# A two-layer hybrid decoder trunk: weight chunks loaded in one 1 MB transfer instead of two 512 KB halves

## The chip, the cores and the metric

The kernel runs on one core of a Trainium2 chip. The metric is device microseconds (us) of one execution; the time before is the median of three runs, 798.71 us (798.71 to 798.78).

## The reference

Two layers (DEPTH 2) over 256 tokens of width 1024, in float32. Each layer normalises x, multiplies it by one wide matrix `w_in`, cuts the columns into the inputs of four branches and four sets of gate logits, runs the branches, merges them under sigmoid gates, projects, adds, and then runs a squared-ReLU MLP of width 4096.

```python
h = rms_norm(x, g_pre_mix)
(a_u, a_v, b_q, b_k, b_v, c_b, c_c, c_x,
 d_cq, d_ckv, d_kr, gate_logits) = split_columns(h @ w_in)
out_a = chunked_sgu(gelu(a_u), gelu(a_v), ...)        # gated MLP over the sequence
out_b = moba_attention(rope(b_q), rope(b_k), b_v)     # attention, 4 heads
out_c = short_conv_mixer(c_b, c_c, c_x, c_w_conv)     # width-3 convolution
out_d = mla_attention(d_cq, d_ckv, d_kr, ...)         # latent attention, 4 heads
merged = sum_i sigmoid(gate_i) * (out_i @ w_branch[i])
x = x + rms_norm(merged @ w_out, g_post_mix)
h = rms_norm(x, g_pre_mlp)
y = square(relu(h @ w_mlp_in)) @ w_mlp_out
x = x + rms_norm(y, g_post_mlp)
```

## The kernel before

Every weight matrix is used once per layer, so the kernel is a stream of weights: 68 chunks per layer, each of 128 partitions by 2048 float32 (1 MB; chunks 4 to 7 have 704 instead of 2048). Precision is kept by splitting: ScalarE (ACT) casts a raw chunk to float32r, `w_hi` (L457), VectorE (DVE) subtracts to get the rest, `w_lo` (L740), and TensorE (PE) takes three products for each pair, hi·hi, hi·lo, lo·hi (L1190 to L1192, or the wide forms L1238 to L1253). `w_hi` and `w_lo` are rings of RING = 4 chunks.

In front of these rings stand RAW = 4 raw buffers of half a chunk (512 KB) each, side by side in one tensor `raw`. A chunk is loaded as two halves (`part_of` numbers them through a layer, 132 of them; chunks 4 to 7 are one part each), half q into buffer q % 4. Each buffer has its own semaphore `raw_landed`. SyncE (SP) issues all loads in program order: before half q it waits until DVE has subtracted half q - 4, the last reader of that buffer (`lo_ready`). ACT's cast of a half waits for that half's landing, and at a chunk's first half for PE to be done with the chunk four earlier (`chunk_used`).

The order on every engine is written out by hand. Chunks of a layer, in order: 0 to 3 (`w_in`, row-major parts, used for token tile t = 0 and then t = 1), 4 to 7 (the latents' columns), 8 to 11 (feature-major parts), 12 to 27 (gates), 28 to 31 (branch projections), 32 to 35 (`w_out`), 36 to 67 (the MLP, in and out alternating, 40 to 63 in a loop). The steps in which the prediction is interested put other work of ACT between casts, and ACT does its work in that order:

- At the turn to layer 1: cast chunk 2; cast the first half of chunk 3; two squares of x for token tile 1 (L470); cast the second half of chunk 3. POOL makes the inverse root mean square from the squares (L1145, L1148, L1150), DVE normalises with it (L756) and then subtracts the second half of chunk 3; PE transposes the normalised rows (L1202) in the middle of chunk 3.
- Chunks 8 to 12: cast 9; tanh and two copies (L532, L535); cast 10; copies and squares of the latents (L539, L544); cast 11; first half of 12; three scaled copies of the transposed latents (L549 to L551), for which PE waits after chunk 10 before it multiplies them (L1370); second half of 12. DVE between subtractions: GELU and layer norm (L853 to L872) before chunk 10's first half, the latents' scaling (L879) before its second half.
- MLP start: first half of 38; two squares; second half of 38; copy of the hidden rows of tile 0; evacuation of transposes; cast 39; cast 40; copy of the hidden rows of tile 1 (L671), which PE transposes (L1280) in the middle of chunk 38.

Small constants (14 loads, L406) and two gain vectors (L415, L416) are in SP's queue between the weight loads.

Of the kernel before, what the change touches and what calls it, by code (L numbers as in the profile page):

```python
# [21 lines left out]
def hybrid_trunk(nc: bass.Bass, x_in: bass.AP, g_pre_mix: bass.AP, w_in: bass.AP, a_ln_g: bass.AP,  # L22
# [39 lines left out]
    CHUNK = 2048  # L62
# [5 lines left out]
    RAW, RING = 4, 4  # L68
    ONE_LOAD = range(C_D, C_FEAT)
    HALVES = 2 * CHUNKS - len(ONE_LOAD)  # L70
# [4 lines left out]
    with ExitStack() as ctx:  # L75
        def sb(name, shape, dt=F32):
            return ctx.enter_context(nc.sbuf_tensor(name, shape, dt))[:]

        def sem(name):
            return ctx.enter_context(nc.semaphore(name))  # L80
# [4 lines left out]
        raw = sb("raw", [P, RAW, CHUNK // 2])  # L85
# [82 lines left out]
        raw_landed = [sem(f"raw_landed{s}") for s in range(RAW)]  # L168
        hi_ready = sem("hi_ready")
        lo_ready = sem("lo_ready")  # L170
# [131 lines left out]
        def shape_of(c):  # L302

            if c < C_D or C_GATE <= c < C_BRANCH:
                return 4, 512
            if c < C_FEAT:
                return 2, D_IN
            if c < C_BRANCH:
                return KT, 256
            if c < C_MLP:  # L310
                return 2, D
            return (KT, FFC) if c < C_IN2 or (c % 2 == 0 and c < CHUNKS - 3) else (2, D)

        def size_of(c):
            k, n = shape_of(c)
            return k * n

        def halves(c):

            return 1 if c in ONE_LOAD else 2  # L320

        def part_of(c, h):

            return 2 * c + h - len([n for n in ONE_LOAD if n < c])

        def view(buf, c):
            k, n = shape_of(c)
            return buf[:, c % RING, 0:k * n].rearrange("p (k n) -> p k n", k=k)

        def both(c):  # L330
            return view(w_hi, c), view(w_lo, c)

        def nth(l, per_layer, i):

            return l * per_layer + i + 1
# [18 lines left out]
        def apart(eng):  # L354

            eng.sem_inc(wait_passed, 1)
# [5 lines left out]
        def _(sp):  # L362
            def load(l, c, src, i=0):
                k, n = shape_of(c)
                m = k // halves(c)
                for h in range(halves(c)):
                    q = part_of(c, h)

                    sp.wait_ge(lo_ready, nth(l, HALVES, q + 8 * i) + 2 * RING - RAW)
                    if c == C_GATE - 1:  # L370
                        apart(sp)
                    dst = raw[:, q % RAW, 0:m * n].rearrange("p (k n) -> p k n", k=m)
                    sp.dma_start(dst, src[:, h * m:(h + 1) * m, :]).then_inc(raw_landed[q % RAW], 16)

            for h in range(2):
                sp.dma_start(x[:, 0, columns(h)], x_v[0, :, columns(h)]).then_inc(x_landed[h], 16)
# [1 line left out]
            for l in range(L):  # L378
# [3 lines left out]
                for c in range(C_D):  # L382
                    g, kh = c // 2, c % 2
                    col = COL_AV + 512 * g
                    load(l, c, w_in_v[l, :, 4 * kh:4 * kh + 4, col:col + 512])
                    if l == 0 and c == 0:
                        for h in range(2):
                            sp.dma_start(x[:, 1, columns(h)], x_v[1, :, columns(h)]).then_inc(x_landed[2 + h], 16)
# [18 lines left out]
                for c in range(C_D, C_FEAT):  # L407
                    k0 = 2 * (c - C_D)
                    load(l, c, w_in_v[l, :, k0:k0 + 2, COL_D:COL_D + D_IN])
                for c in range(C_FEAT, C_GATE):  # L410
                    col = COL_C + 256 * (c - C_FEAT) if c < C_GATE - 1 else 0
                    load(l, c, w_in_v[l, :, :, col:col + 256])
# [16 lines left out]
                with sp.Fori(0, PAIRS) as i:  # L429
                    for b in range(2):  # L430
                        c = C_LOOP + 2 * b
# [17 lines left out]
        def _(act):  # L449
            def split_half(l, c, h, i=0):  # L450

                q = part_of(c, h)
                act.wait_ge(raw_landed[q % RAW], 16 * (l * (HALVES // RAW) + i * (8 // RAW) + q // RAW + 1))
                if h == 0:
                    act.wait_ge(chunk_used, nth(l, CHUNKS, c + 4 * i))
                n = size_of(c) // halves(c)
                nc.scalar.copy(w_hi[:, c % RING, h * n:(h + 1) * n], raw[:, q % RAW, 0:n]).then_inc(hi_ready, 1)  # L457

            def split(l, c, i=0):
                for h in range(halves(c)):  # L460
                    split_half(l, c, h, i)
# [141 lines left out]
            for l in range(L):  # L603
                if l == 0:
                    split_half(l, 0, 0)
                    xT_evacuate(l, 0, 0)
                    split_half(l, 0, 1)
                    x_squares(l, 0, 1)
                    split(l, 1)
                    xT_evacuate(l, 0, 1)  # L610
                    split(l, 2)
                    split(l, 3)
                else:
                    split(l, 2)
                    split_half(l, 3, 0)
                    x_squares(l, 0, 1)
                    split_half(l, 3, 1)
                    xT_evacuate(l, 0, 1)
# [85 lines left out]
                with act.Fori(0, PAIRS) as i:  # L704
                    for b in range(2):
                        c = C_LOOP + 2 * b
# [917 lines left out]
```

## Time and profile before

| | |
|---|---|
| time, median of 3 runs | 798.71 us |
| the profiled execution's own time | 798.79 us |
| its span (first to last instruction) | 797.1 us |
| PE busy (matmul) | 788.2 us, 99% |
| DVE busy | 504.7 us, 63% |
| ACT busy | 401.8 us, 50% |
| weight loads | 256 of 512 KB and 8 of 352 KB; 144.31 MB read from HBM in all |
| issue to landing of a raw load | 3.2 / 4.4 / 7.6 us (least, median, most) |

A matmul is counted as busy from its start to its modelled end, and the next one starts before that, so PE's busy time says only that PE was hardly ever empty. The spaces between the starts of matmuls tell more. "Idle before" at an ACT or DVE instruction, with the releaser behind an arrow, is time in which that engine had nothing it could do.

### The profile page before, as it was taken

To read this page: it belongs to the slowest core of one execution; us is meant where nothing else is said; L and a number is where in the kernel's file an instruction comes from. 1 tells how busy PE (TensorE), PEld (TensorE's weight loads), DVE (VectorE), ACT (ScalarE), POOL (GpSimd) and SP (SyncE) were. 2 spreads that over 40 slices of the span, in tenths; PEclk is the share of its full clock that TensorE was granted. 3 is DMA by queue.
4 is the path that set the end of the run, shared out by engine and by line. 5 is a ranking of instruction groups with operands and counts; after the bars stand their busy time and mean duration, and the time that the engine had idled before them with its cause. 6 is when DMAs were issued, how large, how long until landed. Compare 5 with 4: busy or idle time off the path is not lost.

```text
span 797.1 us, 11170 instructions
## 1 busy us (share of the span) xinstructions
PE 788.2 (99%) x4158; PEld 666.8 (84%) x4158; DVE 504.7 (63%) x690; ACT 401.8 (50%) x611; POOL 57.2 (7%) x88
## 2 busy tenths in 40 slices
PE   8999999999999999999999999999999999999997
PEld 6898777888898888888889887878888988888885
DVE  5588555449777656556576866545687765655663
ACT  5564655444456454444455655555436645444441
POOL 2010000006110000000020100000242000000000
PEclk9999999999999999999999999999999999999999
DMA  7886455654467566666565954455644676666631
GB/s 243 236 262 216 130 159 159 188 185 156 132 196 232 182 189 182 205 190 212 179 186 180 292 163 128 152 179 177 204 136 142 196 223 188 186 200 194 186 121 53
DMA packets 85275, 145.87 MB, mean 183 GB/s; under 512 B 4821, under 2 KB 50277, under 8 KB 85238
## 3 DMA queue, kind: packets, MB, share of 16 engines
q1 hardware_dynamic: 85206, 145.33, 58.1%
q8 instruction: 24, 0.39, 0.2%
q14 instruction: 13, 0.11, 0.0%
q0 software_dynamic: 32, 0.05, 0.0%
HBM read 144.31 MB, written 1.05 MB: 182 GB/s over the span
## 4 chain that ended last, share of the span: by engine, by line
PE 99%; POOL 0%; DVE 0%; POOLq 0%; DVEq 0%; issue 0%; ACT 0%; ACTq 0%
PE banks L1190 24%; PE banks L1192 24%; PE banks L1191 24%; PE banks L1238 11%; PE banks L1239 5%; PE banks L1242 2%; PE banks L1250 1%; PE banks L1202 1%; PE banks L1311 1%; PE banks L1329 1%; PE banks L1273 1%; PE banks L1241 1%; PE banks L1303 1%; PE banks L1386 0%; PE banks L1210 0%; PE banks L1301 0%
## 5 line engine op out<-in xcount | busy, mean ns | idle before, releaser
L740 DVE TENSOR_TENSOR w_lo<-raw,w_hi 128x1024 fp32r<-128x1024 f32 (+1 forms) x264 | 316.2, 1226 | 124.9 <-ACT w_hi L457 124.3
L457 ACT CAST w_hi<-raw 128x1024 fp32r<-128x1024 f32 (+1 forms) x264 | 265.2, 1041 | 116.6 <-PE banks L1192 46.3
L1190 PE MATMUL banks<-w_hi,xT_both 128*128 128x512 f32 (+2 forms) x480 | 182.4, 380 | 0.0
L1192 PE MATMUL banks<-w_hi,xT_both 128*128 128x512 f32 (+2 forms) x480 | 178.2, 371 | 0.0
L1191 PE MATMUL banks<-w_lo,xT_both 128*128 128x512 f32 (+2 forms) x480 | 178.1, 371 | 0.0
L1238 PE MATMUL banks<-xT_both,w_hi 128*128 128x512 f32 x364 | 130.4, 397 | 0.0
L1190 PE MATMUL banks<-w_hi,brT_hi 128*128 128x512 f32 x320 | 125.0, 390 | 0.0
L1192 PE MATMUL banks<-w_hi,brT_lo 128*128 128x512 f32 x320 | 124.5, 389 | 0.0
L1191 PE MATMUL banks<-w_lo,brT_hi 128*128 128x512 f32 x320 | 124.5, 389 | 0.0
L1190 PEld LDWEIGHTS banks<-w_hi,xT_both 128*128 128x128 f32 x480 | 90.5, 188 | 18.0 <-issue 2.0
L1192 PEld LDWEIGHTS banks<-w_hi,xT_both 128*128 128x128 f32 x480 | 90.3, 188 | 15.5
L1191 PEld LDWEIGHTS banks<-w_lo,xT_both 128*128 128x128 f32 x480 | 90.5, 189 | 14.0
L1239 PE MATMUL banks<-xT_both,w_lo 128*128 128x256 f32 x364 | 102.1, 281 | 0.0
L1238 PEld LDWEIGHTS banks<-xT_both,w_hi 128*128 128x128 f32 x364 | 68.5, 188 | 15.1
L1192 PEld LDWEIGHTS banks<-w_hi,brT_lo 128*128 128x128 f32 x320 | 60.1, 188 | 12.8
L1191 PEld LDWEIGHTS banks<-w_lo,brT_hi 128*128 128x128 f32 x320 | 60.1, 188 | 12.6
L1239 PEld LDWEIGHTS banks<-xT_both,w_lo 128*128 128x128 f32 x364 | 68.7, 189 | 2.1
L1190 PEld LDWEIGHTS banks<-w_hi,brT_hi 128*128 128x128 f32 x320 | 60.1, 188 | 11.2
L693 ACT COPY rows<-banks 128x512 f32<-128x512 f32 x28 | 16.4, 587 | 89.0 <-PE banks L1192 87.1
L1070 DVE TENSOR_TENSOR rows<-banks,rows 128x512 f32<-128x512 f32 x28 | 19.4, 692 | 66.2 <-ACT rows L693 66.2
L1179 POOL TENSOR_TENSOR rows<-rows,gate_th 128x512 f32<-128x512 f32 x16 | 26.0, 1654 | 264.7 <-DVE gate_th L960 264.7
L1145 POOL TENSOR_TENSOR ms<-ss,norm_eps 128x1 f32<-128x1 f32 x16 | 9.5, 592 | 394.0 <-ACT rows L479 372.6
(184 smaller groups left out, 764.9 us busy)
## 6 DMA issues: line engine op xcount, KB each, us to landing
raw<-in_w_in_dram SPq DMA_DIRECT2D x96, 512.0 KB, 4.5
raw<-in_w_mlp_in_dram SPq DMA_DIRECT2D x64, 512.0 KB, 4.8
raw<-in_w_mlp_out_dram SPq DMA_DIRECT2D x64, 512.0 KB, 4.2
raw<-in_w_branch_dram SPq DMA_DIRECT2D x16, 512.0 KB, 4.1
raw<-in_w_out_dram SPq DMA_DIRECT2D x16, 512.0 KB, 3.8
raw<-in_w_in_dram SPq DMA_DIRECT2D x8, 352.0 KB, 4.6
x<-in_x_dram SPq DMA_DIRECT2D x4, 256.0 KB, 4.5
gain_pre<-in_g_pre_mlp_dram SPq DMA_DIRECT2D x2, 512.0 KB, 6.8
```

The lines of the kernel that those rows point to most:

```text
L457: nc.scalar.copy(w_hi[:, c % RING, h * n:(h + 1) * n], raw[:, q % RAW, 0:n]).then_inc(hi_ready, 1)
L693: nc.scalar.copy(hidden_part.rearrange("p (f n) -> p f n", f=2), psum[:, bank:bank + 2, S:2 * S]).then_inc(part_copied, 1)
L740: v.tensor_tensor(w_lo[:, c % RING, cut], raw[:, q % RAW, 0:n], w_hi[:, c % RING, cut].bitcast(F32), ALU.subtract).then_inc(lo_ready, 1)
L1070: v.tensor_tensor(hidden_relu[:, k % 2, :].rearrange("p (f n) -> p f n", f=2), psum[:, bank:bank + 2, 0:S], hidden_part.rearrange("p (f n) ...
L1145: g.tensor_tensor(ms[:, row, 0:1], ss[:, row, 0:1], norm_eps[:, 0:1], ALU.add).then_inc(ms_ready, 1)
L1179: g.tensor_tensor(merged[:, j, :], merged[:, j, :], gate_v[:, i, j, :], ALU.add).then_inc(unit_added, 1)
L1190: nc.tensor.matmul(dst, l_hi, r_hi, start=first, stop=False)
L1191: nc.tensor.matmul(dst, l_hi, r_lo, start=False, stop=False)
L1192: return nc.tensor.matmul(dst, l_lo, r_hi, start=False, stop=last)
L1238: nc.tensor.matmul(*wide, start=kt == 0, stop=False)
L1239: nc.tensor.matmul(*narrow, start=False, stop=False)
L1242: last = nc.tensor.matmul(*wide, start=False, stop=True)
```

## The change

Each chunk is loaded by one transfer into two neighbouring raw buffers (0 and 1, or 2 and 3), which are one stretch of the tensor `raw`. `loads_of` says how many transfers a chunk has: one, save chunks 0 and 1 of layer 0, which keep two. The transfer waits for `lo_ready` of the half that last read the second of the two buffers (`q_last`), and it raises the semaphore of the first buffer alone; both casts wait for that semaphore (`landed`). Casts, subtractions, matmuls and their order are as before.

```diff
+        def loads_of(l, c):
+            return 1 if c in ONE_LOAD or (l, c // 2) != (0, 0) else 2
+
+        def landed(l, c, q, i=0):
+            s = q % RAW if c in ONE_LOAD or loads_of(l, c) == 2 else q % RAW // 2 * 2
+            if s % 2 == 0:
+                return raw_landed[s], 16 * (l * (HALVES // RAW) + i * (8 // RAW) + q // RAW + 1)
+            return raw_landed[s], 16 * (1 if c not in ONE_LOAD else l + 2)
...
             def load(l, c, src, i=0):
                 k, n = shape_of(c)
-                m = k // halves(c)
-                for h in range(halves(c)):
+                parts = loads_of(l, c)
+                m = k // parts
+                for h in range(parts):
                     q = part_of(c, h)
-                    sp.wait_ge(lo_ready, nth(l, HALVES, q + 8 * i) + 2 * RING - RAW)
+                    q_last = q if parts == halves(c) else q + 1
+                    sp.wait_ge(lo_ready, nth(l, HALVES, q_last + 8 * i) + 2 * RING - RAW)
...
-                    dst = raw[:, q % RAW, 0:m * n].rearrange("p (k n) -> p k n", k=m)
-                    sp.dma_start(dst, src[:, h * m:(h + 1) * m, :]).then_inc(raw_landed[q % RAW], 16)
+                    dst = raw.rearrange("p s n -> p (s n)")[:, q % RAW * (CHUNK // 2):q % RAW * (CHUNK // 2) + m * n]
+                    sp.dma_start(dst.rearrange("p (k n) -> p k n", k=m), src[:, h * m:(h + 1) * m, :]
+                                 ).then_inc(landed(l, c, q)[0], 16)
...
             def split_half(l, c, h, i=0):
                 q = part_of(c, h)
-                act.wait_ge(raw_landed[q % RAW], 16 * (l * (HALVES // RAW) + i * (8 // RAW) + q // RAW + 1))
+                act.wait_ge(*landed(l, c, q, i))
                 if h == 0:
                     act.wait_ge(chunk_used, nth(l, CHUNKS, c + 4 * i))
```

SP at the turn from layer 0 to layer 1, before: the last three MLP chunks, two gains, chunks 0 to 3 and the first of the small constants.

```order
L373 DMA raw<-in_w_mlp_out_dram 128x1024 [waits lo_ready] x6
L439 DMA gain_post<-in_g_post_mlp_dram 128x1024 [waits y_scaled]
L381 DMA gain_pre<-in_g_pre_mix_dram 128x1024
L373 DMA raw<-in_w_in_dram 128x2x512 [waits lo_ready] x8
L406 DMA vec_rows<-in_c_w_conv_dram 6x128
```

The same place of SP in the change:

```order
L386 DMA raw<-in_w_mlp_out_dram 128x2x1024 [waits lo_ready] x3
L453 DMA gain_post<-in_g_post_mlp_dram 128x1024 [waits y_scaled]
L395 DMA gain_pre<-in_g_pre_mix_dram 128x1024
L386 DMA raw<-in_w_in_dram 128x4x512 [waits lo_ready] x4
L420 DMA vec_rows<-in_c_w_conv_dram 6x128
```

The eight loads of chunks 0 to 3 have become four of twice the rows, each behind one wait instead of two. Further on in SP's queue, chunks 4 to 7, chunks 8 to 11, the two gains and chunks 12 to 27, before:

```order
L373 DMA raw<-in_w_in_dram 128x2x352 [waits lo_ready] x4
L373 DMA raw<-in_w_in_dram 128x4x256 [waits lo_ready] x8
L415 DMA gain_pre<-in_g_pre_mlp_dram 128x1024 [waits xn_ready]
L416 DMA gain_post<-in_g_post_mix_dram 128x1024
L373 DMA raw<-in_w_in_dram 128x2x512 [waits lo_ready] x32
```

And in the change:

```order
L386 DMA raw<-in_w_in_dram 128x2x352 [waits lo_ready] x4
L386 DMA raw<-in_w_in_dram 128x8x256 [waits lo_ready] x4
L429 DMA gain_pre<-in_g_pre_mlp_dram 128x1024 [waits xn_ready]
L430 DMA gain_post<-in_g_post_mix_dram 128x1024
L386 DMA raw<-in_w_in_dram 128x4x512 [waits lo_ready] x16
```

Chunks 4 to 7 stay as they are; every other chunk has one issue where it had two. ACT at the start of the MLP, with the semaphores' numbers, before: the evacuation of the second tile's transposes, the casts of chunks 39 and 40, and the copy of the hidden rows.

```order
L486 CAST xT_both<-banks 128x4x128 [waits xT_psum] x2
L457 CAST w_hi<-raw 128x1024 [waits chunk_used,raw_landed2]
L457 CAST w_hi<-raw 128x1024 [waits raw_landed3]
L457 CAST w_hi<-raw 128x1024 [waits chunk_used,raw_landed0]
L457 CAST w_hi<-raw 128x1024 [waits raw_landed1]
L671 COPY proj<-banks 128x512 [waits chunk_used]
```

And in the change:

```order
L500 CAST xT_both<-banks 128x4x128 [waits xT_psum] x2
L471 CAST w_hi<-raw 128x1024 [waits chunk_used,raw_landed2]
L471 CAST w_hi<-raw 128x1024 [waits raw_landed2]
L471 CAST w_hi<-raw 128x1024 [waits chunk_used,raw_landed0]
L471 CAST w_hi<-raw 128x1024 [waits raw_landed0]
L685 COPY proj<-banks 128x512 [waits chunk_used]
```

Nothing has moved on ACT; the second cast of a chunk waits for the same semaphore as the first.

## Rows read from the trace of the kernel before

**Rows 1.** Page, part 1: busy time and share of each engine.

```profile
PE 788.2 (99%) x4158; PEld 666.8 (84%) x4158; DVE 504.7 (63%) x690; ACT 401.8 (50%) x611; POOL 57.2 (7%) x88
```

**Rows 2.** Waits: who for whom, us in total, times, longest.

```profile
ACT w_hi L457 <- PE banks L1242: 46.1, 24, 2.0
...
ACT w_hi L457 <- DMA raw<-in_w_in_dram: 21.4, 15, 4.3
...
PEld banks L1190 <- DVE w_lo L740: 0.8, 3, 0.3
```

**Rows 3.** Timeline, SP's issues: start, us, what (layer 0, then 1).

```profile
39.75 0.37 SPq L373 DMA_DIRECT2D raw<-in_w_in_dram  x1
...
56.52 0.37 SPq L373 DMA_DIRECT2D raw<-in_w_in_dram  x1
...
218.73 0.37 SPq L373 DMA_DIRECT2D raw<-in_w_mlp_in_dram  x1
...
232.08 0.39 SPq L373 DMA_DIRECT2D raw<-in_w_mlp_in_dram  x1
...
404.38 0.37 SPq L373 DMA_DIRECT2D raw<-in_w_in_dram  x1
...
430.90 0.37 SPq L373 DMA_DIRECT2D raw<-in_w_in_dram  x1
```

**Rows 4.** Timeline, ACT casts that a landing released: [idle before <-releaser].

```profile
43.56 1.05 ACT L457 CAST w_hi<-raw 128x1024 fp32r<-128x1024 f32 x1 [1.58 <-DMA raw<-in_w_in_dram]
...
62.65 1.05 ACT L457 CAST w_hi<-raw 128x1024 fp32r<-128x1024 f32 x1 [0.59 <-DMA raw<-in_w_in_dram]
...
235.74 1.05 ACT L457 CAST w_hi<-raw 128x1024 fp32r<-128x1024 f32 x1 [1.11 <-DMA raw<-in_w_mlp_in_dram]
```

**Rows 5.** Windows: PE, PEld, DVE, ACT, POOL busy, PEclk, DMA share, GB/s.

```profile
29.50:32.00 2.50, 2.50 (x13) 2.07 (x12) 0.90 (x2) 1.60 (x3) 0.00 (x0) 1.00 1.05 385
```

**Rows 6.** Timeline of the turn to layer 1: ACT, POOL, DVE, PE.

```profile
403.37 2.94 ACT L457 CAST w_hi<-raw 128x1024 fp32r<-128x1024 f32 x3
...
406.84 0.64 ACT L470 ACTIVATE rows<-x 128x512 f32<-128x512 f32 x1 [0.53 <-DVE x L779]
...
409.81 0.19 POOL L1148 TENSOR_TENSOR ms<-ms,ss 128x1 f32<-128x1 f32 x1
...
410.73 1.42 DVE L756 SCALAR_TENSOR_TENSOR rows<-x,rstd,gain_pre 128x512 f32<-128x512 f32 x2 [1.05 <-POOL rstd L1150]
...
413.33 0.50 PE L1190 MATMUL banks<-w_hi,xT_both 128*128 128x512 f32 x1
```

**Rows 7.** Timeline of chunks 9 to 12, layer 0; last row layer 1.

```profile
45.79 0.69 DVE L853 SCALAR_TENSOR_TENSOR av<-av_tmp,proj 128x512 f32<-128x512 f32 x1
...
50.87 1.22 DVE L740 TENSOR_TENSOR w_lo<-raw,w_hi 128x1024 fp32r<-128x1024 f32 x1
...
53.28 0.94 DVE L879 TENSOR_SCALAR gate_th<-gate_th,rstdD 128x192 f32<-128x192 f32 x4 [1.20 <-POOL rstdD L1172]
...
56.68 1.05 ACT L457 CAST w_hi<-raw 128x1024 fp32r<-128x1024 f32 x1 [3.48 <-DMA raw<-in_w_in_dram]
...
58.47 0.46 ACT L551 ACTIVATE qTD<-banks,vec_cols 64x256 f32<-64x256 f32 x1
...
63.29 0.49 PE L1370 MATMUL banks<-gate_th,qTD 128*128 128x384 f32 x1
...
452.92 0.49 PE L1370 MATMUL banks<-gate_th,qTD 128*128 128x384 f32 x1
```

**Rows 8.** Timeline of the MLP's start, layer 0: ACT, POOL, PE.

```profile
224.26 0.63 ACT L470 ACTIVATE rows<-x 128x512 f32<-128x512 f32 x1 [0.84 <-DVE x L779]
...
225.06 1.01 POOL L1145 TENSOR_TENSOR ms<-ss,norm_eps 128x1 f32<-128x1 f32 x1 [1.62 <-ACT rows L470]
...
236.69 0.58 ACT L671 COPY proj<-banks 128x512 f32<-128x512 f32 x1
...
238.53 0.27 PE L1280 MATMUL banks<-ident,proj 128*128 128x128 f32 x1
```

## The prediction

> **What bounds the kernel now.** I read the page's busy shares first: PE is busy 788.2 us of a span of 797.1 [rows 1]. Then the table of waits: PE waits for a subtraction (that is, for a weight chunk) three times, 0.8 us in all, while ACT waits for landings of `w_in` halves 15 times, 21.4 us, and for PE to leave a ring slot of an MLP chunk 24 times, 46.1 us [rows 2]. So loading is late here and there, but never late enough to reach PE. A change to the loads can hardly shorten this run; the question is where it makes PE wait. For that I went through the chunks in the timeline, SP's issue, ACT's cast and PE's first use beside each other, and looked where a cast starts at the moment its half lands.
>
> **What the change does to a chunk.** Per layer, 132 transfers become 68 (70 in layer 0). The bytes are the same, and nothing waited for SP's issues (0.37 us each [rows 3]), so the removed ones are worth nothing. What moves is this: the first half of a chunk used to be issued as soon as the first half of two chunks before was subtracted, and could be cast when it had landed. Now it is issued when the second half of two chunks before is subtracted, and it is ready only when the whole 1 MB has landed. The second half is issued when it was before, and is ready later by the time that the other half needs on the way. No half lands earlier, except through a queue that is less crowded.
>
> **The new price: the flight of 1 MB.** The trace has no such load. A half alone takes 39.75 to 43.56 = 3.8 us, and 232.08 to 235.74 = 3.7 us [rows 3, 4]. From below: a chunk that took no longer than a half, 3.7 us. From above: chunk 13's two halves, the first issued at 56.52, the second in at 62.65 beside other loads, 6.1 us [rows 3, 4]. In between: with several loads queued the DMA engines moved 385 GB/s at a share of 1.05, that is, full [rows 5], so a second 524,288 bytes add 1.4 us: 3.7 + 1.4 = 5.1 us, which I take. I call it F.
>
> The Trainium skill ("DMA: Bandwidth & Descriptors", Bandwidth) wants loads batched to at least 1 MB for 75% of peak or more, but its measured span for 1 MB, on another issue path, is 6.15 us. No row here has a 1 MB load; by that figure as an estimate the sum below would be the long rival's, about 15 us.
>
> **Where it is hidden.** In the gate chunks, the branch chunks and the MLP loop a landed half lies in its buffer until PE leaves a ring slot, and it is PE, not a landing, that releases ACT's casts [rows 2]; four chunks, split ahead of PE, hide what little comes late. So the price is to be looked for only where ACT waits for landings, and where ACT's next work in line is something that PE needs soon. Three places have that.
>
> *The turn to layer 1 (once).* Chunk 3 of layer 1 is now issued at 404.38, where its second half was issued [rows 3], and lands at 404.38 + 5.1 = 409.5. Its first cast stood at the end of three that took 2.94 us, started 0.95 apart, at 405.3 [rows 6]; it is 4.2 us late. Queued behind it on ACT are the two squares of x, on which POOL, DVE and PE wait in turn. From the landing: 0.95 to the first square; 1.3 for two squares of 0.64; 0.2 for the read behind them and the step to POOL; 0.9 from POOL's second add to DVE (409.81 to 410.73); 2.6 for two normalising steps, chunk 3's second subtraction and the step to PE (410.73 to 413.33) [rows 6]. That is 6.0, so PE gets there at 415.4 instead of 413.33: 2.1 us, or F - 3.0.
>
> *Chunks 9 to 12 (each layer).* Chunk 9 is issued at 39.75 in layer 0 and at 430.90 in layer 1 (the times of its second half [rows 3]), and lands F later. Both casts follow, then DVE's two subtractions, 3.4 us after the landing in all (a cast of 1.05, two times 1.22 [rows 4, 7], starts overlapping by 0.1); then GELU and layer norm up to chunk 10's first subtraction, 5.1 us (45.79 to 50.87), that subtraction 1.2, the latents' scaling 0.9, chunk 10's second subtraction 1.2 [rows 7]: 11.7 us with the overlaps. This subtraction frees the buffers for chunk 12, whose 1 MB takes another F. Its first cast stands on ACT ahead of the three scaled copies for which PE waits: 2.2 us from the cast's start to the end of the last copy (56.68 to 58.93 [rows 7]). Sum: 39.75 + 5.1 + 11.7 + 5.1 + 2.2 = 63.9, where PE went on at 63.29: 0.6 us. In layer 1: 430.90 + 24.1 = 455.0 against 452.92 [rows 7]: 2.1 us. Both grow by 2F.
>
> *The start of the MLP (each layer).* Chunk 40 is issued at 232.08 [rows 3] and lands at 237.2. Two casts (0.95 each) and the copy of the hidden rows (0.58 [rows 8]) end at 239.7; before, the copy ended at 237.27, and PE transposed from it at 238.53 [rows 8]. 1.15 us a layer, 2.3 us for both, or 2F - 7.9. Chunk 38, just before, is issued at 218.73 [rows 3] and lands at 223.8; its cast pushes the first square from 224.26 to 224.8. That square had idled 0.84 us waiting for DVE, and POOL's add behind it took 1.01 us [rows 8] although the same kind of add takes 0.19 [rows 6]; it can start later and end in the same place. Cost 0 to 0.5 us a layer; I take 0, since POOL's second add is only 0.1 late.
>
> The Trainium skill ("SBUF — State Buffer", SBUF: two separate sides) says that DVE and GpSimd share a port pair as an exclusive lock, so that one blocks fully. The long add fits that. Without such a lock the add would have been short before, and the 0.5 us would be paid: 1 us more in the sum.
>
> *The start.* Chunks 0 and 1 of layer 0 are loaded as before. Chunks 2 and 3 land later by the same F less a half's flight, but PE first does 24 matmuls of token tile 1 on chunks 0 and 1, and that hides it: 0; uncovered it would be up to 1.4 us.
>
> Sum: 2.1 + 0.6 + 2.1 + 2.3 = 7.1 us on the profiled execution's 798.79, so 805.9; the median of the runs is 0.1 below that execution, so 805.8 us. The terms add, since each is a stall of PE at another time, and what follows a stall is late with it.
>
> **Rivals.**
> 1. *A longer flight.* At 6.1 us, chunk 13's pair, the terms are 3.1 + 2.6 + 4.1 + 4.3 = 14.1 us, and chunk 38 adds up to 1: 813 to 814 us. For it: chunk 13 itself. Against: it had other loads beside it, and a queue that the change thins.
> 2. *A shorter flight.* At 4.4 us (a half and half a second one's time) the terms are 1.4 + 0 + 0.7 + 0.9 = 3.0 us: 801.7 us. For it: one issue instead of two, and a start-up paid once. Against: the bytes of the second half must still pass, at 385 GB/s.
> 3. *The ring hides it.* If PE's stock of split chunks decided, no stall would be seen, as none is now but 0.8 us [rows 2]. Then the change is worth 0 to 0.8 us, 798.7 to 799.5, which holds for F near 3.7. Against: in all three places the delay goes through ACT's order to something other than weights, of which there is no stock.
> 4. *Faster.* At the start PE's matmuls wait for chunks 0 and 1. Chunk 2 is now issued at its second half's time, so less is in flight while chunk 1 lands. If chunk 1 came earlier by that and its casts followed, PE would gain at most the 0.8 us that it waits for subtractions [rows 2], 798.0 us; it decides only if all three places above cost nothing. Against: ACT has squares of x to do in between, so an earlier landing is not an earlier cast.
>
> **How the numbers follow.** The forecast, F between 4.5 and 5.8 with the three places stalling, has 0.70 and a range of its own of 802.5 to 811.5; the long flight 0.10, the short flight 0.10, the ring 0.07, faster 0.03. A change under 0.2%, 1.6 us, cannot be told from none here. The forecast and both flights are slower by more: 0.90. The ring's case is the same: 0.07. Faster keeps 0.03, though its mechanism gives less than 0.2%. The range of 801.5 to 812 takes in the short flight and leaves out most of the long one, the ring and the faster case, 0.2 together.
>
> **What would show it right or wrong.** In the new profile: PE idle before L1190 at the turn, before the latents' products, and before the hidden rows' transposes, with about 2, 0.6 and 2, and 1.1 us; raw loads with some 5.1 us from issue to landing; more ACT idle behind landings of `w_in` than the 21.4 us now. Wrong would be: landings at 4 us or less, or PE stalls in the gate chunks or the MLP loop, of which I foresee none, or one of the three places without a stall because a chain that I took as serial runs beside it.

## The result, and the profile of the changed kernel

The changed kernel takes 810.61 us (median of four runs, 810.53 to 811.01), the kernel before 798.75 us (four runs, 798.71 to 800.70) beside it: a ratio of 1.0142, 95% interval 1.0127 to 1.0156. That is 11.9 us where the prediction had 7.1: the direction and the range hold, the size is too small. About 2 us of the 11.9 are not an effect of the change, as the section on the experiments shows; the change itself costs 9.7 to 10.7 us.

The page's busy times answer to [rows 1] and hardly move (PE has 4.6 us more):

```profile
PE 792.8 (98%) x4158; PEld 667.8 (83%) x4158; DVE 504.6 (62%) x690; ACT 401.0 (50%) x611; POOL 55.5 (7%) x88
```

The waits answer to [rows 2]. The view of waits for ACT (who for whom, us in total, times, longest):

```profile
ACT w_hi L471 <- DMA raw<-in_w_in_dram: 42.6, 15, 7.1
...
ACT w_hi L471 <- DMA raw<-in_w_mlp_in_dram: 25.6, 9, 5.5
```

and for PE:

```profile
PE banks L1294 <- ACT proj L685: 2.3, 2, 1.2
PE banks L1384 <- ACT qTD L565: 2.0, 2, 1.4
PE banks L1204 <- DVE w_lo L754: 1.7, 3, 1.0
PE banks L1371 <- DVE gate_th L893: 1.1, 1, 1.1
```

ACT waits as often for `w_in` as before and twice as long. PE's matmuls, which waited for nothing in the kernel before once its start was over, now wait 7.1 us for four things, and only one of them is a weight chunk (`w_lo`, 1.7 us); the others are the hidden rows' copy, the latents' copies and the latents' normalising, which ACT and DVE do late.

The loads in the page's list of DMA issues (KB each, median us from issue to landing):

```profile
raw<-in_w_in_dram SPq DMA_DIRECT2D x46, 1024.0 KB, 5.1
raw<-in_w_mlp_in_dram SPq DMA_DIRECT2D x32, 1024.0 KB, 5.4
raw<-in_w_mlp_out_dram SPq DMA_DIRECT2D x32, 1024.0 KB, 4.9
```

The flight of 1 MB is what was forecast. The turn to layer 1, in the timeline, beside [rows 3, 6] (SP's issue, ACT's cast and square, PE's next two stops):

```profile
408.91 0.37 SPq L386 DMA_DIRECT2D raw<-in_w_in_dram  x1
...
414.16 1.05 ACT L471 CAST w_hi<-raw 128x1024 fp32r<-128x1024 f32 x1 [4.26 <-DMA raw<-in_w_in_dram]
415.12 0.62 ACT L484 ACTIVATE rows<-x 128x512 f32<-128x512 f32 x1
...
416.62 0.47 PE L1204 MATMUL banks<-w_hi,xT_both 128*128 128x512 f32 x1 [0.96 <-DVE w_lo L754]
...
420.12 0.50 PE L1204 MATMUL banks<-w_hi,xT_both 128*128 128x512 f32 x1 [0.48 <-DVE w_lo L754]
```

Chunk 3 is issued at 408.91 and cast at 414.16, and the squares stand behind it, as foretold. Chunks 9 to 12 of layer 1, beside [rows 7], from chunk 9's issue to PE's latents' products:

```profile
437.69 0.37 SPq L386 DMA_DIRECT2D raw<-in_w_in_dram  x1
...
451.65 1.87 POOL L1186 TENSOR_TENSOR rstdD<-msD,minus_half 128x4 f32<-128x4 f32 x1
...
453.55 0.94 DVE L893 TENSOR_SCALAR gate_th<-gate_th,rstdD 128x192 f32<-128x192 f32 x4 [0.91 <-POOL rstdD L1186]
...
454.55 0.33 PE L1371 MATMUL banks<-ident,gate_th 128*128 128x128 f32 x1 [1.13 <-DVE gate_th L893]
...
455.65 0.38 SPq L386 DMA_DIRECT2D raw<-in_w_in_dram  x1
...
460.86 1.05 ACT L471 CAST w_hi<-raw 128x1024 fp32r<-128x1024 f32 x1 [7.11 <-DMA raw<-in_w_in_dram]
461.81 0.47 ACT L563 ACTIVATE qTD<-banks,vec_cols 128x256 f32<-128x256 f32 x1
...
463.05 0.59 PE L1384 MATMUL banks<-gate_th,qTD 128*128 128x384 f32 x1 [1.36 <-ACT qTD L565]
```

The chain of the prediction is there link by link, and one more: POOL's power of four columns (the latents' inverse root) begins while DVE subtracts a weight half and takes 1.87 us, and DVE sits idle 0.91 us for it. PE stops twice, before the latents' transposes and before their products. The start of the MLP in layer 0, beside [rows 8]:

```profile
235.13 0.39 SPq L386 DMA_DIRECT2D raw<-in_w_mlp_in_dram  x1
...
240.52 2.00 ACT L471 CAST w_hi<-raw 128x1024 fp32r<-128x1024 f32 x2 [5.54 <-DMA raw<-in_w_mlp_in_dram]
242.41 0.58 ACT L685 COPY proj<-banks 128x512 f32<-128x512 f32 x1
...
243.05 0.33 PE L1294 MATMUL banks<-ident,proj 128*128 128x128 f32 x1 [1.18 <-ACT proj L685]
```

One lateness was not foretold. At the very start four small products spread the gain row over the partitions. In the profile before, and then in the changed kernel's:

```profile
6.08 2.01 PE L1413 MATMUL banks<-gain_post,ones_row 1*128 1x512 f32 x4
```

```profile
6.09 3.77 PE L1427 MATMUL banks<-gain_post,ones_row 1*128 1x512 f32 x4
```

They begin at the same time, behind the same 16 transposes, and take 2.01 and 3.77 us.

To see what each place costs, each matmul on weights is compared with the same one of the kernel before; its lateness grows in steps at these places, and drifts by little more than 0.1 us elsewhere. Steps in us, by place (the second line is the forecast; the lines below it are the experiments of the next section):

| kernel | start | 9-12, layer 0 | MLP, layer 0 | turn | 9-12, layer 1 | MLP, layer 1 | at the end | without start |
|---|---|---|---|---|---|---|---|---|
| changed | 1.96 | 0.91 | 1.70 | 2.23 | 3.43 | 1.64 | 11.86 | 9.9 |
| forecast | 0 | 0.6 | 1.15 | 2.1 | 2.1 | 1.15 | 7.1 | 7.1 |
| after_again | -0.22 | 1.25 | 1.85 | 2.12 | 3.43 | 2.09 | 10.49 | 10.7 |
| late | 0.10 | 0 | 0.56 | 0.64 | 0.82 | 0.32 | 2.43 | 2.3 |
| joint | 1.99 | 0 | 0 | 0.89 | 0.28 | 0 | 3.23 | 1.2 |
| late_joint | -0.29 | 0.74 | 1.48 | 2.34 | 3.54 | 1.49 | 9.26 | 9.6 |
| reorder | 1.96 | 0 | 1.21 | 1.20 | 1.79 | 1.37 | 7.60 | 5.6 |
| halved_all | 1.96 | 0 | 0 | 0 | 0 | 0 | 2.00 | 0.0 |
| halved_912 | 2.00 | 0 | 1.90 | 2.11 | 0 | 1.84 | 7.82 | 5.8 |
| halved_mlp | 1.98 | 1.00 | 0 | 2.10 | 3.56 | 0 | 8.65 | 6.7 |
| squares_early | 1.96 | 0.73 | 1.82 | 2.23 | 2.58 | 1.77 | 11.06 | 9.1 |
| reorder_more | 0.05 | 0 | 0.16 | 1.13 | 0.81 | 0.45 | 2.58 | 2.5 |

### The profile page after: what moved, and what is told of

It reads as the page before. It is cut to its first block, busy times and chain, and to the rows that moved or that the text cites. A ratio compares the mean times of both kernels' runs of the same rounds, so it can differ in the third digit from the quotient of the medians.

```text
span 808.9 us, 10898 instructions
## 1 busy us (share of the span) xinstructions
PE 792.8 (98%) x4158; PEld 667.8 (83%) x4158; DVE 504.6 (62%) x690; ACT 401.0 (50%) x611; POOL 55.5 (7%) x88
## 3 DMA queue, kind: packets, MB, share of 16 engines
HBM read 144.31 MB, written 1.05 MB: 180 GB/s over the span
## 4 chain that ended last, share of the span: by engine, by line
PE 86%; DMA 5%; DVE 4%; ACT 2%; POOL 1%; issue 1%; POOLq 0%; DVEq 0%; ACTq 0%; SPq 0%
PE banks L1204 20%; PE banks L1205 20%; PE banks L1206 20%; PE banks L1252 11%; PE banks L1253 5%; DMA raw<-in_w_in_dram 3%; DVE w_lo L754 2%; PE banks L1256 2%; DMA raw<-in_w_mlp_in_dram 1%; ACT w_hi L471 1%; PE banks L1325 1%; PE banks L1343 1%; PE banks L1287 1%; PE banks L1255 1%; PE banks L1216 1%
## 5 line engine op out<-in xcount | busy, mean ns | idle before, releaser
L1204 PE MATMUL banks<-xT_both,w_hi 128*128 128x256 f32 x128 | 37.2, 291 | 0.3 <-DVE w_lo L754 0.3
```

The costliest lines, as they stand in the source:

```text
L1204: nc.tensor.matmul(dst, l_hi, r_hi, start=first, stop=False)
```

## The experiments

The theory: the change costs time only at the three places, because there something that PE needs stands behind a late landing on ACT; the landing is late because the issue waits for the second buffer *and* the first cast waits for both halves; the 2 us at the start have another cause. The rivals: the 1 MB transfer itself is slow; the price is spread over all loads; PE waits for weights; the start belongs to the change.

**The start: after_again**, the changed kernel once more. 

> The changed kernel once more, to see whether its first 2 us of lateness (four gain products of 1.05 us against 0.59 before) belong to the change. If TensorE's pace there is chance, some of the runs lie near 808.6 and some near 810.6 us, and some of the runs of the kernel before near 800.7; if the change causes it, all lie near 810.6.

Measured: 808.71, 809.27, 810.80 and 811.49 us, and with the first four runs eight in all, two at 808.7 to 809.3 and six at 810.5 to 811.5. The 47 runs of the kernel before that were made beside the experiments fall into the same two groups: 25 from 798.53 to 798.99, and 22 from 800.68 to 800.89. This time the profile caught the shorter start:

```profile
5.90 1.98 PE L1427 MATMUL banks<-gain_post,ones_row 1*128 1x512 f32 x4
```

So the start has two lengths, 2 us apart, in both kernels; the first comparison had mostly the short one on one side and only the long one on the other. Compared like with like, the change costs 9.9 to 10.5 us (808.71 and 809.27 against 798.8) or 9.7 to 10.7 (810.53 to 811.49 against 800.8). Taken together, with both starts mixed on both sides, the ratio is 1.0139, interval 1.0121 to 1.0157. Below, every time is given with its start: short / long. Which run has which is known by a profile for one run of each kernel. For the others the mean granted clock of the run tells it: 0.996 or 0.997 in all 25 runs of the short group of the kernel before, 0.998 to 1.000 in all 22 of the long one (the last section says why). One run of joint, 800.49 us at 0.998, is put by its time.

**The two halves of the change apart: late, joint, late_joint.** All three are the kernel before, with its two transfers and two semaphores (excerpts; `whole` holds for every chunk of two halves but chunks 0 and 1 of layer 0).

```
 late:
 -  sp.wait_ge(lo_ready, nth(l, HALVES, q + 8 * i) + 2 * RING - RAW)
 +  q_last = part_of(c, 1) if whole(l, c) else q
 +  sp.wait_ge(lo_ready, nth(l, HALVES, q_last + 8 * i) + 2 * RING - RAW)
 joint, in ACT's split_half:
 +  if h == 0 and whole(l, c):
 +      act.wait_ge(raw_landed[(q + 1) % RAW], ...)
 late_joint: both
```

> The kernel before, its two halves and two semaphores kept, but both halves of a chunk issued only when the second's buffer is free. Theory (the price is paid at three places a layer, where ACT waits for a landing with something PE needs queued behind, and it is the later issue plus the wait for both halves): the first half lands 1.4 us before the whole chunk would, so the turn keeps 0.9, chunks 9 to 12 of layer 1 0.9, the two MLP starts 0.4 each, layer 0's chunks 9 to 12 nothing: 801.3 us, or 803.3 if the start shows gain products of 1.05 us instead of 0.59. Rival (the one 1 MB transfer is what costs): 798.7 to 799.5, since the transfers are halves as before.

> The kernel before, halves issued each at its own time as before, but the cast of the first half waits for both landings. Theory: the second half flies alone in 3.7 to 4.2 us instead of 5.2, so chunks 9 to 12 of layer 1 cost 0.7, the turn 0.7, the MLP starts and layer 0's chunks 9 to 12 nothing: 800.2 us, or 802.1 with the slower gain products at the start. Rival (the wait for a whole chunk alone is the price): most of the change's 9.9 us at the three places, 806 to 809.

> Both edits together: two transfers of 512 KB issued back to back when the second buffer is free, the first cast waiting for both. This has the changed kernel's issue and landing rules and only the size of a transfer differs. Theory: as the changed kernel, 9.9 us at the three places and perhaps 0.3 more for a second issue: 808.5 to 810 with 0.59 us gain products at the start, 810.5 to 812 with 1.05. Rival (a 1 MB transfer is slow by itself): under 804.

Measured: late 801.2 to 801.8 / 803.4 to 804.6; joint 799.7 to 800.5 / 801.8 to 802.6; late_joint 808.07 to 809.76 / 810.68. All three are near what the theory had, with the long runs of late up to 1.3 us above it. Each edit alone costs 2.3 and 1.2 us at the places, both together 9.6: not the sum. That either delay alone is mostly taken up by slack that was there, and that the second finds none left, is the reading that fits; no run measures the slack itself. late_joint moves 512 KB at a time and shows the waits of the changed kernel almost to the digit:

```profile
PE banks L1287 <- ACT proj L678: 2.2, 2, 1.1
PE banks L1377 <- ACT qTD L558: 1.9, 2, 1.4
PE banks L1197 <- DVE w_lo L747: 1.7, 4, 0.8
PE banks L1364 <- DVE gate_th L886: 1.1, 1, 1.1
```

Start for start, its runs lie within 0.7 us of the changed kernel's range. So the size of the transfer is not what costs; the rule for issuing it and the rule for using it are.

**Where it is paid: halved_all, halved_912, halved_mlp.** The changed kernel, in which a few chunks are loaded in halves again (excerpt; `HALVED` names the chunks, and `landed` counts to match).

```
 -  return 1 if c in ONE_LOAD or (l, c // 2) != (0, 0) else 2
 +  if (l, c // 2) == (0, 0) or (l, c) in HALVED or (C_LOOP in HALVED and c >= C_LOOP and c % 4 == 0):
 +      return 2
 +  return 1
```

> The changed kernel with only chunks 3 (layer 1), 9, 10, 12, 38 and 40 loaded in two halves again, each with its own semaphore (chunk 40's load stands in the loop, so chunks 44, 48 and so on are halved with it); the other 1 MB loads stay. Theory: the whole price lies at these chunks, so it is gone: 798.8 to 799.3, or 800.8 to 801.3 with the slower start. Rival (the price is spread over all the loads): 16 of 22 or so halved chunks are a sixth of all, so 807 or 809.

> The same with only chunks 9, 10 and 12 of both layers halved. Theory: 0.9 us of layer 0 and 3.5 of layer 1 come back: 804.4, or 806.4 with the slower start; PE's idle times before the latents' work are gone, those at the turn and at the MLP starts stay. By the prediction's own terms only 2.7 would come back: 806.1 or 808.1.

> The same with only chunks 38 and 40 of both layers halved (and 44, 48 and so on, which share chunk 40's load). Theory: 1.65 us per layer come back, 0.3 of it by chunk 38: 805.5, or 807.5 with the slower start. By the prediction's own terms 2.3: 806.5 or 808.5.

Measured: halved_all 798.63 to 799.01 / 800.83 to 800.91, which are the two groups of the kernel before (1.0003, interval 0.9991 to 1.0014), with 103 of the 128 chunks of two halves still loaded in one transfer: at these the larger load costs nothing and gains nothing. halved_912 804.59 and 804.70 / 806.61 to 807.34; halved_mlp 805.46 and 806.79 / 807.43 to 808.99. In the table each takes away the steps of its place and leaves the others. All of the price lies at 23 of the 128 chunks that have two halves (12 of these 23 stand in the MLP loop or right behind it, where PE waits for nothing); by the prediction's own terms for these places too little would have come back, and these terms are where it erred. What PE waited for in halved_912:

```profile
PE banks L1301 <- ACT proj L692: 2.6, 2, 1.4
...
PE banks L1211 <- DVE w_lo L761: 1.3, 2, 0.8
```

Both waits for the latents' work are gone; those at the MLP starts and at the turn stand.

**Whether it is ACT's order: reorder.** All loads stay as in the changed kernel (excerpt).

```
 -  split_half(l, 3, 0); x_squares(l, 0, 1)           (turn)
 +  x_squares(l, 0, 1); split_half(l, 3, 0)
 -  split_half(l, s + 3, 0); side_step(l, s + 1)      (s == 9)
 +  side_step(l, s + 1); split_half(l, s + 3, 0)
 -  split(l, C_LOOP); hidden_copy(1)                  (MLP)
 +  hidden_copy(1); split(l, C_LOOP)
```

> The changed kernel with all its 1 MB loads, and only ACT's order altered at three places: the copy of the hidden rows ahead of chunk 40's casts, the latents' three scaled copies ahead of chunk 12's first cast, the squares of x ahead of chunk 3's first cast in layer 1. Theory (the price comes through what is queued on ACT behind a landing): the landings stay as late as they are, and the MLP starts give back 1.35 each, the latents' copies 0.9 in layer 0 and 1.6 in layer 1, the turn 1.05 (DVE's normalising stays behind chunk 3's first subtraction): 6.2 us, 802.5 with the 0.59 us gain products at the start and 804.5 with those of 1.05. Rival (PE waits for the weights themselves, so the order on ACT does not matter): 808.7 or 810.7.

Measured: 804.22 to 804.85 / 806.38, some 2 us above what was expected. The latents' copies gave back all they should (the steps of 0.91 and 1.64 are gone), the turn 1.03 of 1.05, but the MLP starts only 0.3 to 0.5 each instead of 1.35. The profile says why: the copy is early now, at 238.58, and what comes next on ACT and DVE stands behind chunk 40 (ACT, then PE's next stop):

```profile
238.58 0.59 ACT L685 COPY proj<-banks 128x512 f32<-128x512 f32 x1 [4.59 <-PE banks L1206]
239.60 2.00 ACT L471 CAST w_hi<-raw 128x1024 fp32r<-128x1024 f32 x2 [0.43 <-DMA raw<-in_w_mlp_in_dram]
241.50 0.58 ACT L696 ACTIVATE rows<-banks 128x512 f32<-128x512 f32 x1
```

```profile
244.47 0.47 PE L1204 MATMUL banks<-w_hi,brT_hi 128*128 128x512 f32 x1 [0.84 <-DVE brT_lo L1096]
```

The hidden tiles' rectifying (L696), its square and DVE's rest of it (L1096) are now what PE waits for. The mechanism held, the expectation had looked one instruction deep.

**The link that the chain missed: squares_early.** In the changed kernel ACT does the latents' copies and squares ahead of chunk 10's casts (excerpt):

```
 -  elif s == 10:
 +  elif s == 7:
 +      side_step(l, s + 1)
 +      split(l, s + 3)
 +  elif s in (8, 10):
 +      split(l, s + 3)
```

> The changed kernel with one move on ACT: the latents' copies and squares ahead of chunk 10's casts, so that POOL's power for the latents can end before DVE's subtraction of chunk 10 starts beside it (in layer 1 of the changed kernel the power took 1.87 us there and DVE sat idle 0.91). Theory (that idle time is the part of chunks 9 to 12 of layer 1 that the prediction's chain missed): the gap goes, chunk 12 is issued 0.9 to 1.0 earlier in layer 1, PE's lateness there falls from 3.45 to 2.5; layer 0, where the gap was not, stays at 0.9 to 1.0: 807.8, or 809.8 with the slower start. Rival (the late landings alone make the 3.45): no change, 808.8 or 810.8.

Measured: 807.69 to 808.15 / 809.33 and 809.84. In layer 1 the lateness of chunks 9 to 12 falls from 3.43 to 2.58 and layer 0, where the gap was not, keeps most of its own (0.73, against 0.91 and 1.25 in the two profiles of the changed kernel). POOL's power, and DVE's scaling behind chunk 10's first subtraction, which now follows it without a gap:

```profile
449.54 1.08 POOL L1189 TENSOR_TENSOR rstdD<-msD,minus_half 128x4 f32<-128x4 f32 x1
```

```profile
451.44 1.22 DVE L757 TENSOR_TENSOR w_lo<-raw,w_hi 128x1024 fp32r<-128x1024 f32 x1
452.57 0.74 DVE L896 TENSOR_SCALAR gate_th<-gate_th,rstdD 128x192 f32<-128x192 f32 x3
```

**All orders together: reorder_more.** reorder and squares_early in one kernel, with `split(l, C_LOOP)` behind both hidden tiles on ACT and on DVE (excerpt).

```
 -  hidden_copy(1); split(l, C_LOOP); hidden_hi(0); hidden_hi(1)           (ACT)
 +  hidden_copy(1); hidden_hi(0); hidden_hi(1); split(l, C_LOOP)
 -  split(l, C_LOOP); for k in range(2): hidden_square(k); hidden_low(k)   (DVE)
 +  for k in range(2): hidden_square(k); hidden_low(k) ... split(l, C_LOOP)
```

> All 1 MB loads stay; the orders of the first reordered kernel and of the early squares together, and at the MLP start chunk 40 is cast and subtracted behind the two hidden tiles on ACT and on DVE, not only behind the hidden rows' copy. Theory (the price is what stands behind a late landing in ACT's and DVE's order): left are 1.2 at the turn, 0.9 before chunk 10 of layer 1 and 0.3 per layer by chunk 38, 2.7 in all: 801.5, or 803.5 with the slower start. Rival (chunk 40 itself is late for PE by then): a new wait for chunk 40's subtraction of 0.5 to 1 us a layer, 802.5 to 805.5.

Measured: 801.37 / 803.18 to 803.65. With the loads of the changed kernel, 7.4 of the 9.9 us are back by nothing but the order on two engines. No version beat the kernel before: its PE is 99% busy [rows 1], and halves in the right places only reach it.

**What the two starts are: early_gain.** The kernel before, with one number changed:

```
 -  keep_warm(16)
 +  keep_warm(8)
```

> The kernel before with 8 instead of 16 warm-up transposes ahead of the gain products at the start, which then start at about 4.5 us (the gain row landed by 4.4) instead of 6.1. Theory (the two levels of the start are the pace of these four products and nothing that the loads do): with products of 1.05 us throughout they end at 8.3 instead of 9.9, and with a rise near 6.1 us at 7.0 instead of 8.1: 797.7 in the better runs and 799.2 in the others, against 798.8 and 800.8. Rival (the warm-up is what makes TensorE rise, and half of it is too little): all runs in the slower group, 799.2 or more.

Measured: twelve runs from 798.92 to 800.07, in one broad group; 0.9997, interval 0.9988 to 1.0006. The gain row landed later than expected and all four products are at the slow pace:

```profile
4.90 3.78 PE L1413 MATMUL banks<-gain_post,ones_row 1*128 1x512 f32 x4 [0.44 <-DMA gain_post<-in_g_pre_mix_dram]
```

So the better runs became worse and the others better, and the two groups are gone, as they should be if these products' pace makes them. The forecast of 797.7 for a rise in mid-product failed, and the rival came true, save that three runs lie just under its 799.2: all twelve runs have a mean granted clock of 0.998 to 1.000, as the long starts have. The rise came early in 25 of 47 runs after 16 transposes and in none of 12 after 8. This count shows that the edit does it; whether by the fewer transposes or by the products' earlier start, no run tells.

## Why the prediction was right or wrong, step by step

**The bound and the flight were right.** PE is the bound, loads were not late for it in the kernel before, and F is 5.1 us for `w_in` and 5.4 for `w_mlp_in`, against 5.1 taken. The Trainium skill's measured 6.15 us ("DMA: Bandwidth & Descriptors", Bandwidth), on another issue path, was not met here. So no rival of a longer flight is needed for the excess.

**The places were right, and no others.** The table has no step in the gate chunks, the branches or the MLP loop, and halved_all takes all of it away.

**The turn was right:** 2.1 foretold, 2.23 measured. Half of it is not the squares, though, but chunk 3's own first subtraction, for which PE stops at 416.62: with the squares out of the way, reorder gets back 1.03 and keeps 1.20.

**Chunks 9 to 12 were mis-sized:** 0.6 and 2.1 foretold, 0.91 (1.25 with the short start) and 3.43 measured. In layer 0 the flights are the difference: from issue to cast 5.32 and 5.18 us, and 5.38 and 5.46 with the short start, for 5.1. In layer 1 the chain ran 437.69 to 463.05, 25.4 us instead of 24.1. Flights of 5.28 and 5.18 for 5.1 are 0.3 of that; the rest, 0.98, is the stretch from chunk 10's first subtraction to the end of its second, 4.19 us where the prediction's terms make 3.2. The term "the latents' scaling 0.9" left out that the scaling waits for POOL's power. A gap of 1.20 us stands in [rows 7], ahead of the very scaling that was counted, and was overlooked; squares_early shows the one of the changed kernel to be worth 0.85. The gap could not simply be added to both layers: it stands where the power begins beside chunk 10's first subtraction or after it, in layer 0 before the change and in layer 1 with it. The prediction also saw only the second of PE's two stops; that did not change the sum, since the later one is set by the same chain.

**The MLP start was mis-sized:** 1.15 per layer foretold, 1.64 to 1.70 measured. Chunk 38, taken as 0 within bounds of 0 to 0.5, costs 0.32 and 0.34 of it. Its cast does push the square, but the prediction's "it can start later and end in the same place" failed. The place is the end of DVE's subtraction of chunk 38's first half: POOL's add ends 0.05 us behind it, at 226.07 before [rows 8] and 229.33 now, and that subtraction is late with the landing. Before, then changed:

```profile
224.80 1.22 DVE L740 TENSOR_TENSOR w_lo<-raw,w_hi 128x1024 fp32r<-128x1024 f32 x1
```

```profile
228.06 1.23 DVE L754 TENSOR_TENSOR w_lo<-raw,w_hi 128x1024 fp32r<-128x1024 f32 x1 [0.30 <-ACT w_hi L471]
...
228.72 0.61 POOL L1159 TENSOR_TENSOR ms<-ss,norm_eps 128x1 f32<-128x1 f32 x1 [2.42 <-ACT rows L484]
```

Of the 3.26 us between the two ends, 2.87 are lateness that the kernel had by then, and 0.39 are this place's own. The Trainium skill's exclusive lock between DVE and GpSimd ("SBUF — State Buffer", SBUF: two separate sides) had spoken for zero. The traces agree with the lock, since the add ends behind the subtraction either way; the zero did not follow from it. Chunk 40's own 1.38 and 1.30 stand against 1.15: its flight, 5.36 and 5.3 us for 5.1, is the difference.

**The start was costed at 0, and rightly,** as far as the change goes: halved_all keeps 1 MB loads for chunks 2 and 3 and starts like the kernel before. But 805.8 was reckoned from runs with the short start, which the changed kernel had in two of eight runs. Sum: 7.1 foretold; 0.1 at the turn, 1.6 at chunks 9 to 12 and 1.0 at the MLP starts are missing, and make 9.9; 2.0 more is the start, which is luck and no part of the mechanism.

**The rivals.** The long flight's 14.1 us did not come, nor its landings; the short flight, the ring and the faster case are excluded by the flights measured and by the 9.7 us that are the least between runs of like start.

## What to carry to other kernels

Before a transfer is made larger, look for what is queued behind its first use, on the engine that unpacks it, and count what stands there to the end, the waits in square brackets of each counted row among it. Two delays that are each mostly hidden can cost more together than their sum (here 9.6 us against 2.3 and 1.2), so a change that issues later and completes together is to be costed as one. And where a kernel's start has two lengths, compare like with like before an effect of its size is explained.

## What the runs showed of the hardware

**The clock at the start.** The four gain products follow each other by 0.43 us in the short start and 0.85 in the long one, a factor of two, as between TensorE's levels of 2.4 and 1.2 GHz. The view's granted clock reads 1.00 in both stretches (before, then changed: stretch, us, busy times, PEclk, DMA share, GB/s):

```profile
6.08:8.10 2.02, 2.02 (x5) 0.70 (x4) 0.00 (x0) 1.04 (x1) 0.00 (x0) 1.00 1.02 350
```

```profile
6.08:9.90 3.82, 3.78 (x5) 1.15 (x4) 0.00 (x0) 1.04 (x1) 0.00 (x0) 1.00 1.03 337
```

But the view prints 1.00 also where the trace has no record of the clock yet, so the second 1.00 is no reading. The traces' own records tell the two starts apart. In the kernel before, the clock rises to the upper level at 6.19 us, within the first product, falls to the lower at 9.60, after PE had waited 0.84 us for the first normalised rows, and rises for good at 13.01. In the changed kernel the first record is the rise at 15.23. A stretch of each before the last rise, both filled with transposes that follow each other by 0.21 us (at 17.32 in the kernel before, with 1.00 on record, they do so by 0.11):

```profile
10.00:11.00 1.00, 1.00 (x7) 1.00 (x6) 1.00 (x2) 0.47 (x2) 0.00 (x0) 0.50 1.05 397
```

```profile
11.00:12.00 1.00, 1.00 (x6) 1.00 (x5) 1.00 (x2) 0.14 (x1) 0.00 (x0) 1.00 0.51 195
```

So it is in all 13 traces: the five with the short start have an early rise, at 5.4 to 6.9 us, and the fall behind it; the eight others have their first rise at 13.8 to 15.4. The spell at the lower level is on record in the short start alone, and this is why the shorter runs have the lower mean clock.

What went before is alike in both: 16 transposes from 2.48 on, at the pace of the lower level. The Trainium skill ("TensorE: Matmul & The Clock Gate", Part 1: The HAM clock gate) says that the gate's window runs free and does not begin anew with a kernel, so that the rise varies from run to run. By that rule the same program starts in either way, and the runs agree: 25 and 22 of the kernel before.

**POOL beside DVE.** In the 13 traces 133 of POOL's short adds begin while DVE subtracts a weight half. None ends before that subtraction does: 119 end 0.05 or 0.06 us behind it, 11, which begin in its last 0.1 us, 0.09 to 0.11 behind it, and 3 end 0.05 us behind a second subtraction that follows at once. So they take anything from 0.19 to 2.09 us. Beside DVE's scaling of rows out of PSUM (L772) the add takes its 0.19. POOL's power over four columns takes 1.02 us alone; where it begins beside a DVE operation (23 of 26 times) it ends 0.87 or 0.88 us behind that operation's end, whichever it is. That makes 1.87 us beside the subtraction, and 1.08 in squares_early, where a scaling is about to end.
